# A tile's state update placed between the two value blocks of the next tile

## What was changed

The call of `update(n - 1)`, with the `spread_sums(2)` that stands behind it in tile 1, moves from in front of both value blocks to between them. The other engines' programs stay as they are.

```diff
             forget_column(n, 3)
+            values(n, 0)
             update(n - 1)
             if n == 1:
                 spread_sums(2)
-            for b in range(BLK):
-                values(n, b)
+            values(n, 1)
             if n < OWN:
                 for g in range(BLK):
                     flip_keys(n, g)
```

## The computation

```python
h = _rmsnorm(x, mix_norm[l])
u, v, q, f, i, og, gates = _split_cols(h @ w_in[l], IN_SIZES)
# recurrence, 4 heads, state 128 x 128
forget = lb + (1.0 - lb) * jax.nn.sigmoid(f);  k = (1.0 - lb) * jax.nn.sigmoid(-f)
G = jnp.cumsum(jnp.log(forget), axis=2)
o = einsum(A(q, k, G), v=i) + einsum(q * jnp.exp(G), state)
state = jnp.exp(G_last) * state + einsum('bhjd,bhje->bhde', k * jnp.exp(G_last - G), i)
# behind it: gMLP branch, merge gates, output projection, gated ConvFFN, final RMSNorm
```

## Baseline

| | before |
|---|---|
| median of 3 runs | 570.52 us (570.1 to 570.63) |
| profiled execution: time | 571.54 us |
| profiled execution: span of the slowest core | 569.8 us |
| spans of the cores | 565.7 to 569.8 us |
| TensorE busy (PE) | 560.5 us, 98% |
| VectorE busy (DVE) | 434.1 us, 76% |
| ScalarE busy (ACT) | 311.1 us, 55% |
| TensorE's share of the chain that ended last | 96% |
| mean granted TensorE clock | 0.994 to 0.996 of full speed |

### Profiler output for the unedited kernel

The page is one execution under the profiler, slowest core; times in us unless marked ns, Lnnn a source line. Parts: engine busy times, 40 slices in busy tenths (PEclk is TensorE's granted clock), DMA queues, the critical chain, the costliest instruction groups (busy, mean ns, idle before and its releaser), DMA issues.

```text
span 569.8 us, 10569 instructions; the slowest of 8 cores (565.7 to 569.8 us)
## 1 busy us (share of the span) xinstructions
PE 560.5 (98%) x4300; PEld 540.7 (95%) x4300; DVE 434.1 (76%) x777; ACT 311.1 (55%) x484; POOL 1.7 (0%) x8
## 2 busy tenths in 40 slices
PE   7999999999999999999999999999999999999995
PEld 7989999898999989989999999999999999999995
DVE  2799996977869475946848888889998888885652
ACT  3785555374644205446338554666776666656541
POOL 1000000000000000000000000000000000000000
PEclk9999999999999999999999999999999999999998
DMA  7953123030300003354333565554776556547741
GB/s 213 292 186 117 30 81 112 1 112 0 112 1 2 1 0 106 121 182 154 116 103 110 185 195 174 175 162 148 217 217 196 186 185 185 183 152 223 227 141 74
DMA packets 26912, 76.61 MB, mean 134 GB/s; under 512 B 2288, under 2 KB 9712, under 8 KB 26864
## 3 DMA queue, kind: packets, MB, share of 16 engines
q1 hardware_dynamic: 26864, 75.94, 42.2%
HBM read 74.88 MB, written 1.05 MB: 133 GB/s over the span
## 4 chain that ended last, share of the span: by engine, by line
PE 96%; DMA 2%; DVE 0%; ACT 0%; issue 0%; DVEq 0%; SPq 0%; ACTq 0%
PE bank L1277 23%; PE bank L1270 23%; PE bank L1271 23%; PE bank L1390 5%; PE bank L1391 5%; PE bank L1392 5%; PE bank L1426 2%; DMA raw<-w_units 2%; PE bank L1500 1%; PE bank L1405 1%; PE bank L1484 1%; PE bank L1486 1%; PE bank L1485 1%; PE bank L1363 0%; PE bank L1626 0%; PE bank L1627 0%
## 5 line engine op out<-in xcount | busy, mean ns | idle before, releaser
L765 DVE TENSOR_TENSOR w_lo<-raw,w_hi 128x1024 fp32r<-128x1024 f32 x116 | 141.3, 1221 | 63.0 <-ACT w_hi L445 62.6
L445 ACT ACTIVATE w_hi<-raw 128x1024 fp32r<-128x1024 f32 x116 | 122.5, 1057 | 67.6 <-PE bank L1277 44.2
L1270 PE MATMUL bank<-h_hi,w_hi 128*128 128x258 f32 x528 | 129.7, 283 | 0.0
L1271 PE MATMUL bank<-h_lo,w_hi 128*128 128x258 f32 x528 | 129.4, 282 | 0.0
L1270 PEld LDWEIGHTS bank<-h_hi,w_hi 128*128 128x128 f32 x528 | 99.6, 189 | 0.1
L1271 PEld LDWEIGHTS bank<-h_lo,w_hi 128*128 128x128 f32 x528 | 99.6, 189 | 0.1
L1277 PE MATMUL bank<-h_hi,w_lo 128*128 128x258 f32 x528 | 74.2, 283 | 0.0
L1277 PEld LDWEIGHTS bank<-h_hi,w_lo 128*128 128x128 f32 x528 | 68.0, 189 | 0.0
L1270 PE MATMUL bank<-h_hi,res_hi 128*128 128x256 f32 x248 | 59.0, 281 | 0.0
L1271 PE MATMUL bank<-h_lo,res_hi 128*128 128x256 f32 x248 | 58.1, 277 | 0.0
L1271 PEld LDWEIGHTS bank<-h_lo,res_hi 128*128 128x128 f32 x248 | 46.6, 188 | 0.0
(11 more groups left out here) (285 smaller groups left out, 1042.8 us busy)
## 6 DMA issues: line engine op xcount, KB each, us to landing
raw<-w_units SPq DMA_DIRECT2D x119, 512.0 KB, 3.6
x_in<-x_t SPq DMA_DIRECT2D x7, 1024.0 KB, 7.1
staged<-w_units SPq DMA_DIRECT2D x5, 512.0 KB, 13.4
x_early<-x_t SPq DMA_DIRECT2D x2, 512.0 KB, 9.3
out<-fin SPq DMA_DIRECT2D x4, 256.0 KB, 2.2
masks<-masks_in SPq DMA_DIRECT2D x1, 512.0 KB, 9.6
gm_w<-gm_wt SPq DMA_DIRECT2D x1, 256.0 KB, 17.2
lnb_row<-ln_b SPq DMA_DIRECT2D x1, 256.0 KB, 8.5
```

What stands on the lines that cost most here:

```text
L445: act.activation(dst[:, :, :], src[:, :, :], ACT.Copy).then_inc(hi_made, 1)
L765: dve.tensor_tensor(lo[:, :, :], place_of(u)[0][:, :, :], hi[:, :, :].bitcast(F32), ALU.subtract).then_inc(lo_made, 1)
L1270: pe.matmul(dst, hi[:, k, :], rhs_hi(k), start=first and n == 0, stop=False)
L1271: pe.matmul(dst, hi[:, k, :], rhs_lo(k), start=False, stop=False)
```

## Forecast, written ahead of the run

The prediction took TensorE as the bound, with 96% of the chain that ended last. About 2.8 us for tile 1 and 0.1 us for changes of matmul kind gave 570.5 + 2.9 = 573.4 us, range 572.2 to 575.2.

## Timing with the edit

Change in run time: +0.69%.

| | before | after |
|---|---|---|
| median of 6 runs each | 570.58 us | 574.88 us |
| ratio, 95% interval | | 1.0069 (1.0054 to 1.0083) |
| profiled execution: time | 571.54 us | 573.87 us |
| profiled execution: span of the slowest core | 569.8 us | 572.1 us |

The kernel became slower by 0.69%, which is 3.9 us (3.1 to 4.7). On a second chip the same change gave 1.0077 (1.0062 to 1.0091), 4.4 us on 569.85. The two profiled executions are only 2.3 us apart, since the one of before was above its median and the one of after is the fastest of its six.

What follows compares the result with a forecast made beforehand.

Steps and rivals of the forecast that it cites:

- Tiles 2 to 6 unchanged: Tiles 2 to 6: update and first value block end together as before, VectorE has 0.9 us of slack; no effect expected.
- changes of matmul kind: On TensorE: a further 0.1 us lost to changes of matmul kind.
- Tile 7 has the room: Tile 7: VectorE gets the update about 5.4 us later; recurrence preparation and streamed weights' remainders seem to have that room.
- The chain of tile 1: Tile 1: sum of squares for tile 2 slips to about 58.7, reciprocal 2.85 us late, TensorE loses about 2.8 us.
- One reading: Start of tile 2: its matmuls were said to have paused until 66.33 for the second half of its input already.
- The strongest way in which it could have ended not slower: TensorE's later stages, held by weight transfers, use the 2.8 us to run ahead; time stays 570.5 us; same 0.07, faster 0.04.
- main term: Tile 1: TensorE loses about 2.8 us to the late sum of squares and doesn't get it back.

Runs made afterwards that it cites:

- a longer filling: The changed kernel with 15 and 6 matmuls of constants in TensorE's two waits of tile 1, against the kernel before: 575.24 us, ratio 1.0099.
- three traces: Profiles of the change (574.88 us), its repeat (574.00 us) and the kernel before with only tile 1's sum of squares moved behind the first value block (574.26 us).
- the sum in front of everything: The changed kernel with only tile 1's sum of squares put back before the first value block, against the kernel before: 571.80 us, ratio 1.0024.

## Looking back

### Why the prediction held, and what it missed

The change made the kernel slower by 0.69% (3.1 to 4.7 us), and the cause is one small call that moved along with the state update: in tile 1 the sum of squares for tile 2's normalisation came 5.5 us later, behind a value block. With that sum alone moved and every update in its old place the kernel lost 0.68%; with tile 1 as before and only the updates of tiles 2 to 7 moved, the ratio was 1.0013 (0.9996 to 1.0029).

- **Tiles 2 to 6 unchanged: held, nearly.** The prediction had update and value block change places and VectorE come to the state later than both, so that nothing waits. In tiles 3 to 6 nothing waits. In tile 2 VectorE waited for the update on three cores, 1.49 us on the one that had lost its clock, and TensorE waited for none of it. A tile takes 0.05 us more: starts of tiles 4 and 5 in the trace after are 141.76 and 166.52, 24.76 us apart, where before they were 24.71. Taken for each of tiles 2 to 6, with 0.03 us in tile 7, that makes 0.28 us, which the prediction had at 0.1 us for changes of matmul kind. But there are as many changes between float32 and fp32r matmuls as before; the extra time stands at the start of the value blocks, where the first matmuls start up to 0.236 us apart instead of 0.227, and now both blocks stand behind other matmuls. Why they start slowly isn't shown.
- **Tile 3, which the prediction left at nothing:** on 4 of 8 cores after it took 25.15 us instead of 24.76, at a granted clock of 1.00, with its forget matmuls 0.118 us apart instead of 0.113. The repeat of the change shows the same on 4 of 8 cores, the kernel with TensorE's two waits in tile 1 filled with matmuls of constants on 4, and the one with the sum alone moved on 3. Before, and with only tiles 2 to 7 changed, no core shows it, and none with a longer filling that delayed tile 2 by 4.67 us instead of 2.72. So it goes with that delay of tile 2 and not with the late updates; its cause stays open.
- **Tile 7 has the room: held.** VectorE waited 6.6 us for the late update instead of 1.1, worked through the recurrence's preparation later, and had the weights' remainders ready in time: TensorE's matmuls from the first column behind the tiles to the first of `v` start at the same distances as before, within 0.01 us.
- **The chain of tile 1: held, with its size.** Sum, root, reciprocal, normalised input and its remainder follow each other. The table load in front of the root, which had delayed it before, was done beforehand (it started at 51.50 and the root at 56.92), and VectorE waited 2.59 us for the root with nothing else that it could do first in its order. Counted from the end of tile 1's forget columns, the reciprocal started at 8.20 us instead of 5.37 (one core of each trace), 2.83 late, where 2.85 was forecast. One reading was off: the matmul at 66.33 in the trace before was no end of a pause, as the one in front of it had started at 66.22. VectorE had finished that half of the input at 66.23, just in time, so there was no slack and the delay went through. The forecast loss on TensorE was 2.8 us; all cores lost 2.61 to 2.76 us, 2.72 on average. TensorE didn't get it back: from the first column behind the tiles to the last matmul it took 350.7 us before and after, in the mean of the cores.
- **The missed step: the prediction counted TensorE's wait in tile 1, and not what that wait does to its clock.** After waits of 1.64 and 0.64 us, with only 0.66 us of transposes between them, some cores ran 3.4 us at half clock, 1.2 GHz instead of 2.4: 7 of 24 in three traces, and tile 2 took 1.44 us longer on them than on the others. Counted by the mean clock, which is rougher, it is 37 of 88 cores in 11 executions of the change (0.993 or less); before it was 2 of 120 on one chip and 3 of 128 on another. With matmuls of constants in the two waits the delay of tile 2 stayed 2.72 us on every core, no core of 40 had such a clock, and the loss was 0.54% (0.37 to 0.72) where the change on another chip lost 0.77% (0.62 to 0.91). That filling keeps the clock up is shown; these two intervals overlap, so what it gains in time is not shown by them. The Trainium skill, "TensorE: Matmul & The Clock Gate", Part 1, What's actually happening, says that the clock is set by how busy TensorE has been recently; the trace agrees (0.51 in the 3.4 us behind the waits, 1.00 on the cores with filled waits), though 17 of the 24 cores with the same unfilled waits kept 1.00 too.

The terms add up for the mean core: 2.72 for tile 1, 0.28 for the tiles behind it, 0.20 for tile 3 (0.39 on half of the cores) and an estimated 1.44 x 24/48 = 0.72 for the clock make 3.92 us. Measured on the chip where 24 of 48 cores lost the clock, the cores' mean span went from 567.28 to 571.14 us, 3.86. Without the clock's term it is 3.20 us, and with the waits filled the mean span rose by 3.20 on the other chip, closer than the spread of the cores warrants. The time goes by the slowest of eight cores, and in each of the three traces the slowest core is one of the seven. So the forecast loss of 2.9 us came out 1.0 us below the 3.9 us of the ratio: its main term was right to 0.1 us, but the clock and tile 3 were not in it.

The strongest way in which it could have ended not slower, weight transfers that let TensorE catch up, didn't happen, as the 350.7 us behind the tiles show.

### What to carry to other kernels

When a block of work moves in an in-order engine's program, look at everything that moves with it: here the large part was free wherever its reader came late, and two small matmuls that head another engine's chain set the price. Give a chain's first link its place by the time that the chain needs back to the same engine (here 9.3 us, from 56.40 to 65.73, of which the order of the work left about 6.6). And where the new wait falls on TensorE, count a possible fall of its clock on top, on some of the cores; in a kernel timed by its slowest core it can be the one that counts, as in all three traces here. Matmuls of constants in the wait kept the clock up here, but a filling that lasted longer than the wait delayed tile 2 by 4.67 us instead of 2.72.

### What the runs showed of the hardware

- Behind two idle times of 1.64 and 0.64 us, 0.66 us apart, the granted clock fell to 0.51 for 3.4 us on 7 of 24 cores in three traces; cores with the same waits in the same execution kept 1.00.
- At a granted clock of 1.00 the same fp32r matmuls of 256 columns can run 0.118 us apart instead of 0.113: half of the cores did so for about 11 us in tile 3 after the change. The cause stays open.
- A matmul of two float32 operands (128 columns) leaves two records of about 0.11 us each, as much as the single record of an fp32r one of 256 columns (0.113 us): 15 calls of the former showed as 30 records and 3.5 us.
- Work on TensorE can cover a wait that no row of a trace shows: with the sum in front of everything TensorE waited 1.2 us for the sum's lower part, where before the state update's 1.7 us lay over that.
